# Down projection of experts 0 to 6 with the slots stationary: split operands at 512 columns a product, the last 32 slots in four column groups

**Profile.** One profiled execution on the slowest core, in us unless ns is written; L12 is line 12 of the kernel. 1 busy time (PEld: TensorE's weight loads), 2 busy tenths in 40 slices (PEclk: granted clock), 3 DMA queues, 4 the chain that ended last, 5 costly groups with the idle time before them and its releaser, 6 DMA issues. The chain is left out here.

```text
span 1783.0 us, 29654 instructions
## 1 busy us (share of the span) xinstructions
PE 1721.7 (97%) x12688; PEld 1620.7 (91%) x12688; DVE 591.9 (33%) x950; ACT 477.5 (27%) x852; POOL 255.0 (14%) x323
## 2 busy tenths in 40 slices
PE   7999998999999998899999889999999999999988
PEld 6877998999999997897789869999999999999988
DVE  3444535443344434644345410101011010111355
ACT  5232544222122325431226330101101010101352
POOL 5642221000000003044321120000000000002010
PEclk9999999999999999999999959999999999999999
DMA  5345261222222322223432327686776868667512
GB/s 167 84 87 120 62 225 55 88 99 98 83 88 94 110 74 92 75 72 97 79 97 91 131 105 243 201 289 217 241 248 212 291 199 281 219 236 283 182 34 87
DMA packets 70038, 260.03 MB, mean 146 GB/s; under 512 B 9816, under 2 KB 10336, under 8 KB 69904
## 3 DMA queue, kind: packets, MB, share of 16 engines
q1 hardware_dynamic: 56736, 219.52, 37.2%
q0 software_dynamic: 13184, 38.79, 8.2%
HBM read 237.20 MB, written 21.31 MB: 145 GB/s over the span
## 5 line engine op out<-in xcount | busy, mean ns | idle before, releaser
L685 PE MATMUL lin<-h_hi,whi 128*128 128x260 f32 x1616 | 433.7, 289 | 23.3 <-DVE h_lo L1659 23.3
L685 PE MATMUL lin<-h_lo,whi 128*128 128x260 f32 x1616 | 425.2, 285 | 0.0
L685 PEld LDWEIGHTS lin<-h_hi,whi 128*128 128x128 f32 x1616 | 309.1, 191 | 33.1 <-issue 27.7
L685 PE MATMUL lin<-h_hi,wlo 128*128 128x260 f32 x1616 | 328.4, 285 | 0.0
L685 PE MATMUL lin<-zreg,wreg 128*128 128x160 f32 x2304 | 322.8, 301 | 2.8 <-issue 2.8
L685 PEld LDWEIGHTS lin<-zreg,wreg 128*128 128x128 f32 x2304 | 317.4, 191 | 5.0 <-issue 4.9
L685 PEld LDWEIGHTS lin<-h_lo,whi 128*128 128x128 f32 x1616 | 308.2, 191 | 0.6
L685 PEld LDWEIGHTS lin<-h_hi,wlo 128*128 128x128 f32 x1616 | 252.1, 191 | 0.0
L1656 DVE TENSOR_TENSOR wlo<-wreg,whi 128x1024 fp32r<-128x1024 f32 (+1 forms) x140 | 180.5, 1291 | 92.8 <-ACT whi L1172 90.7
L1172 ACT ACTIVATE whi<-wreg 128x1024 fp32r<-128x1024 f32 (+1 forms) x140 | 152.0, 1089 | 70.8 <-DMA wreg<-in_ffn_w_down 26.8
L685 PE MATMUL lin<-region_b,wreg 128*128 128x160 f32 x1056 | 151.9, 300 | 0.0
(11 more groups left out here) (312 smaller groups left out, 2235.1 us busy)
## 6 DMA issues: line engine op xcount, KB each, us to landing
wreg<-in_moe_w_gate SPq DMA_DIRECT2D x72, 512.0 KB, 4.3
wreg<-in_moe_w_up SPq DMA_DIRECT2D x72, 512.0 KB, 4.4
wreg<-in_moe_w_down SPq DMA_DIRECT2D x48, 704.0 KB, 5.3
wreg<-in_w_in_slabs SPq DMA_DIRECT2D x44, 512.0 KB, 3.6
wreg<-in_ffn_w_gate SPq DMA_DIRECT2D x22, 512.0 KB, 3.4
wreg<-in_ffn_w_up SPq DMA_DIRECT2D x22, 512.0 KB, 3.5
wreg<-in_ffn_w_down SPq DMA_DIRECT2D x16, 704.0 KB, 4.1
ring_more<-in_moe_w_down SPq DMA_DIRECT2D x16, 704.0 KB, 5.5
```

The source lines that it names most:

```text
L685: return nc.tensor.matmul(out, lhsT, rhs, start=start, stop=stop)
```

**Old kernel.**

- median of 3 runs: 1786.06 us (1785.92 to 1787.34)
- the profiled execution's own time: 1784.76 us
- its span in the profile: 1783.0 us
- PE busy: 1721.7 us, 97% of the span
- DVE, ACT, POOL busy: 591.9, 477.5, 255.0 us

**Reference program.**

```
def _swiglu(h, wg, wu, wd):
    return (jax.nn.silu(h @ wg) * (h @ wu)) @ wd

    for e in range(N_EXPERTS):
        y = y + gates[..., e:e + 1] * _swiglu(h, wg[e], wu[e], wd[e]).astype(jnp.float32)
```

**Change tried.** For e = 0 to 6 the down projection changes its roles. For the first 128 slots, a chunk of `gs` (128 channels x 128 slots) becomes the stationary operand and a 128-row slab of `wd` the moving one, in two halves of 512 columns. The output is then rows of slots already, and accumulates over the 11 chunks in two banks of `aux`. Both operands are split: ACT rounds `gs` (`round_gs`) and the weight slab (`round_dw`) to float32r, DVE makes the remainders (`low_gs`, `low_dw`), and PE does three products for each half. The rounded slab `dw` has three places and its remainder two; the first three chunks are rounded and two remainders made ahead, behind the last gate and up slabs (`AHEAD` = 3). For the 32 further slots PE uses plain float32: the 32 slots are stationary, 256 weight columns move, and the four quarters of the 1024 columns go to four groups of 32 PSUM rows of one `lin` bank. This comes in three runs, after chunks 3, 7 and 10, and each is followed by a batch of `slots_in` for the next expert (3, then 3 and 2 chunks). `rows_out`, the copies to `ytb` and the copies of rows per slab are gone for these experts; ACT and DVE copy each half of the 128 rows once and two quarters of the 32 rows each. The ring gets 11 places and the down weights 11 slabs of 512 KB in their own layout (the last expert keeps the old one). Expert 7 keeps the old code. The fallback `experts_by_all`, which isn't run here, and a few semaphores are adapted.

```
-RING = 10
-E_SLABS = 2 * FCH + DC
+RING = 11
+E_SLABS = 3 * FCH
+AHEAD = 3
...
+        with nc.sbuf_tensor("dw", [P, 5, DM], f32r) as dw:
...
+        def gs_part(part, k):
+            return (whi, wlo)[part][:, k // 3, DM + k % 3 * P:DM + (k % 3 + 1) * P]
+        def dw_part(part, n):
+            return dw[:, n % 3 if part == 0 else 3 + n % 2, :]
...
+        def xg_at(k):
+            return aux[:, k // 3 % 2, k % 3 * CAP:(k % 3 + 1) * CAP]
+        def extra_bank(e):
+            return (e * 2 * FCH + 3) % 4
+        def extra(e, j):
+            return lin[CAP2 * j:CAP2 * (j + 1), extra_bank(e), 0:DM // 4]
+        XG_ACT, XG_DVE = (0, 1, 2, 6, 7), (3, 4, 5)
...
# SP
+                            elif e < NE - 1:
+                                src = A["moe_w_down"][0, e, (n - 2 * FCH) * P:(n - 2 * FCH + 1) * P, :]
...
# PE
-                    def rows_out(e, d):
...
+                    def slots_in(e, ks):
+                        for k in ks:
+                            nc.tensor.transpose(xg_at(k)[:, 0:P], xs[:, 0, k * P:(k + 1) * P], ident)
+                        for k in ks:
+                            last = nc.tensor.transpose(xg_at(k)[:, P:CAP], xs[0:CAP2, 1, k * P:(k + 1) * P], ident[0:CAP2, 0:CAP2])
+                        last.then_inc(xg_t, len(ks))
...
                     def slab_slots(e, n, kc, rhs):
...
+                        if n == 1 and e:
+                            pe.wait_ge(ys_act, e)
+                            pe.wait_ge(ys_dve, e)
...
+                    def down(e):
+                        if e:
+                            pe.wait_ge(ys_act, e)
+                            pe.wait_ge(ys_dve, e)
+                        for ks in ((0, 1, 2, 3), (4, 5, 6, 7), (8, 9, 10)):
+                            for k in ks:
+                                n = e * FCH + k
+                                pe.wait_ge(dw_hi, n + 1)
+                                pe.wait_ge(gu_ok, SLICES[0] * GU_P + n + 1)
+                                for a in range(2):
+                                    at = slice(512 * a, 512 * (a + 1))
+                                    mm(aux[:, 2 + a, :], gs_part(0, k), dw_part(0, n)[:, at], k == 0, False)
+                                    mm(aux[:, 2 + a, :], gs_part(1, k), dw_part(0, n)[:, at], False, False)
+                                pe.wait_ge(dw_lo, n + 1)
+                                for a in range(2):
+                                    at = slice(512 * a, 512 * (a + 1))
+                                    last = mm(aux[:, 2 + a, :], gs_part(0, k), dw_part(1, n)[:, at], False, k == FCH - 1)
+                                last.then_inc(yx_t, 1)
+                            pe.wait_ge(dve_out, e * FCH + FCH - 1)
+                            for k in ks:
+                                for j in range(4):
+                                    last = mm(extra(e, j), gs[:, k, P:CAP], ring(2 * FCH + k)[:, DM // 4 * j:DM // 4 * (j + 1)], k == 0, k == FCH - 1)
+                                last.then_inc(moe_done, 1)
+                            if ks[0] == 0:
+                                pe.wait_ge(xs_in, (e + 1) * 32)
+                                slots_in(e + 1, (0, 1, 2))
+                            elif ks[0] == 4:
+                                slots_in(e + 1, (3, 4, 5))
+                                pe.wait_ge(xg_act, DC // 2 + len(XG_ACT) * e + 3)
+                                slots_in(e + 1, (6, 7))
...
# ACT
+                    def round_gs(e, i):
+                        act.wait_ge(dve_out, e * FCH + i + 1)
+                        cp(gs_part(0, i), gs[:, i, 0:P]).then_inc(gu_hi_ok, 1)
+                    def round_dw(e, k):
+                        n = e * FCH + k
...
+                        act.wait_ge(moe_in[k], 16 * 3 * (e + 1))
+                        if n >= 3:
+                            act.wait_ge(yx_t, n - 2)
+                        cp(dw_part(0, n), ring(2 * FCH + k)[:, 0:DM]).then_inc(dw_hi, 1)
...
+                    def rows_act(e):
+                        act.wait_ge(y_stored, e * 32 + 32)
+                        act.wait_ge(yx_t, e * FCH + FCH)
+                        cp(ys0[:, 0:DM // 2], aux[:, 2, :])
+                        act.wait_ge(moe_done, (e + 1) * E_SLABS)
+                        for j in range(2):
+                            last = cp(ys1[0:CAP2, DM // 4 * j:DM // 4 * (j + 1)], extra(e, j))
+                        last.then_inc(ys_act, 1)
...
+                                if i and e < NE - 1:
+                                    round_gs(e, i - 1)
+                                if i >= FCH - AHEAD and e < NE - 1:
+                                    round_dw(e, i - FCH + AHEAD)
...
+                            round_gs(e, FCH - 1)
+                            for k in range(FCH):
+                                if k + AHEAD < FCH:
+                                    round_dw(e, k + AHEAD)
+                                if k == 3:
+                                    slots_act(e + 1, (0, 1, 2))
+                                if k == 7:
+                                    slots_act(e + 1, (6, 7))
+                            rows_act(e)
...
# DVE
+                    def low_dw(e, k):
+                        n = e * FCH + k
+                        dve.wait_ge(dw_hi, n + 1)
+                        if n >= 2:
+                            dve.wait_ge(yx_t, n - 1)
+                        tt(dw_part(1, n), ring(2 * FCH + k)[:, 0:DM], dw_part(0, n).bitcast(f32), ALU.subtract).then_inc(dw_lo, 1)
...
+                                if i and e < NE - 1:
+                                    low_gs(e, i - 1)
+                                if i >= FCH - AHEAD + 1 and e < NE - 1:
+                                    low_dw(e, i - FCH + AHEAD - 1)
...
+                            low_gs(e, FCH - 1)
+                            for k in range(FCH):
+                                if k + AHEAD - 1 < FCH:
+                                    low_dw(e, k + AHEAD - 1)
+                                if k == 7:
+                                    slots_dve(e + 1, (3, 4, 5))
+                            rows_dve(e)
```

More of the change, by code:

```diff
@@ L431, in _ @@
                     for e in range(NE):
-                        for n in range(E_SLABS):
+                        for n in range(E_SLABS if e < NE - 1 else 2 * FCH + DC):
                             m = e * E_SLABS + n
@@ L975, in first_slots_in, with rows_out @@
                         last.then_inc(xg_t, 1)
[L977 to L985, removed]
-                    def rows_out(e, d):
[L989 to L993, removed]
+                    def slots_in(e, ks):
[4 more added lines that the diff above has]
+                        last.then_inc(xg_t, len(ks))
+                    def rows_out(d):
+                        pe.wait_ge((act_out, dve_out)[d % 2], (NE * 2 * FCH + d) // 2 + 1)
+                        if d >= 2:
+                            pe.wait_ge(ys_dve, NE - 1 + d - 1)
                         nc.tensor.transpose(aux[:, 2 + d % 2, 0:P], ytb[:, d % 2, 0:P], ident)
@@ L1069, in experts_by_slots @@
                                     combine(n // 2 - 6)
-                            pe.wait_ge(dve_out, (e * E_SLABS + 2 * FCH) // 2 - 1)
-                            for d in range(DC):
-                                slab_slots(e, 2 * FCH + d, FCH, gs)
-                                if e + 1 < NE:
-                                    slots_in(e + 1, d)
-                                if d:
-                                    rows_out(e, d - 1)
-                                if e == NE - 1 and d >= 2:
-                                    put(d - 2)
-                        rows_out(NE - 1, DC - 1)
+                            if e < NE - 1:
+                                down(e)
+                        pe.wait_ge(dve_out, NE * FCH - 1)
+                        for d in range(DC):
+                            slab_slots(NE - 1, 2 * FCH + d, FCH, gs)
+                            if d:
+                                rows_out(d - 1)
+                            if d >= 2:
+                                put(d - 2)
+                        rows_out(DC - 1)
                         project_p(1, 0)
@@ new lines, in experts_by_slots @@
+                            round_gs(e, FCH - 1)
+                            for k in range(FCH):
+                                if k + AHEAD < FCH:
[5 more added lines that the diff above has]
+                            rows_act(e)
+                        log_exp_table()
@@ new lines, in experts_by_slots @@
+                        for d in range(DC):
+                            if d in (4, 6):
+                                split(ple_base(1), ple_base(1) % 2, d // 2 - 2, DC)
+                            if d >= 3:
+                                square_acc7(d - 3)
+                            if d:
+                                rows7_act(d - 1)
```

(7 more changed lines are left out.)

214 lines of the change are left out of this document (104 added, 110 removed).

**Estimate beforehand.** PE, busy for 97% of the span, was taken as the bound. Per expert 14.5 + 4.75 + 1.0 + 2.5 + 0.2 = 23.0 against 29.6 us, 46 less in seven: 1786.06 - 46 = 1740, range 1728 to 1778.

**Outcome.** Change in run time: -2.6%.

| | before | after |
|---|---|---|
| median of the comparison | 1786.70 us (4 runs, 1785.92 to 1791.21) | 1742.18 us (4 runs, 1739.54 to 1743.75) |
| profiled execution | 1784.76 us | 1741.73 us |
| its span | 1783.0 us | 1740.0 us |

The ratio is 0.9744, with a 95% interval of 0.9724 to 0.9765. The forecast was 1740.

The account below looks back on a forecast made before the run.

Parts of the forecast that it names:

- Main products: Down projection of the first 128 slots: 66 float32r products of 512 columns at 0.220 us, 14.5 us an expert (14.2 to 15.6).
- The 32 further slots: Down projection's 88 float32 instructions of 256 columns: four column groups run side by side, 4.75 us an expert instead of 19.0.
- rival without overlap: Products of the 32 further slots in 32-row column groups don't overlap: 7.6 us lost per expert, 1839 us; chance 0.08.
- Visits: Start and exit of each run of column-group products: 0.33 us, three times an expert, 1.0 us.
- Transposes: `slots_in` keeps its 16 transposes in batches of 3, 3 and 2: 2.5 us an expert (1.8 to 3.8).
- DVE: Remainders keep pace with PE barely, only chunk 2 late: 0.2 us an expert allowed, up to 1.
- Row copies: Copies of output rows that the next expert's slab 1 waits for: no cost while under slab 0's 2.17 us.
- Clock: Rival: the 23 us run at 1.2 GHz, some 16 us lost per expert, 1855 us; chance 0.04.
- Transfers: Weight slabs requested in bursts, SP's queue holding only slabs needed later, DMA share 0.79: no cost.
- two groups at a time: Rival for the 32 further slots: only two column groups overlap, 9.5 us, 1.9 saved per expert, 1773 us; chance 0.17.

Follow-up runs that it names:

- the runs with fewer groups: Changed kernel with the four quarters of the 32 further slots in two column groups (1777.25 and 1772.03 us, two stream orders) or in one (1839.41 us).
- the run with 256 columns: Changed kernel with the main products in quarters of 256 columns, 132 float32r products an expert instead of 66 of 512; 1740.03 us.
- the one with two groups in turn: Changed kernel with the four quarters in two column groups, both quarters of one group first in the stream, then both of the other; 1772.03 us.

**Why the prediction was right.**

The sum was 23.0 us for what stood in place of 29.6; the chain gives 70.88 - 48.01 = 22.87 (48.01 is gate and up alone, the x352 link of the runs with fewer groups; the prediction had 47.81). Term by term:

- *Main products.* Predicted 66 x 0.220 = 14.5. Measured 5.51 / 24 = 0.2296 each, 15.15 us. The term was mis-sized in the step that takes half the float32 slope (0.418 ns) for a column and reads 0.011 us of the 260-column product as a fixed cost that "512 columns would hide": the run with 256 columns shows 0.443 ns a column and 2.7 ns fixed. The upper bound, 0.1198 scaled by the columns (0.236), was nearer.
- *The 32 further slots.* Predicted 4.75 by reading as a queue for each group. Measured 4.75: 11 x 0.432. The runs with two groups and one give 4.70 and 14.18 more, against 4.75 and 14.26 by turns, and the time of the rival without overlap, 1839, is what the kernel with one group took.
- *Visits.* Predicted 0.33 each, 1.0. Measured (1.86 + 1.86 + 1.43 - 4.75) / 3 = 0.13 each, 0.40.
- *Transposes.* Predicted 2.5. The links of `slots_in` sum to 2.16, and the first main products behind each batch come 0.2 us late (5.72 and 4.33 us, against 5.51 and 18 x 0.2296 = 4.13): 2.57 in all.
- *DVE.* Predicted 0.2 late. Measured none, with 0.44 to spare, but with one chunk less ahead 1.16: the step "DVE barely" holds.
- *Row copies.* Predicted nothing under slab 0. PE goes from the last visit into slab 0 and slab 1 without a wait, and the 32x256 copies end at 1566.88, 1.0 us after slab 0's start at 1565.88.
- *Clock.* 1.00 in the stage, so this rival didn't occur. Its price was added up wrongly: 23 us at half the clock are 46, 16.4 more than the 29.6 of before, and seven times that on top of 1786 is 1901; the prediction put it on top of 1740.

So the sum is right within 0.13 us partly because errors cancel: +0.65 for the main products against -0.6 for the visits and -0.2 for DVE. Seven experts gave 45.3 of the 46.

The step that failed outright is *Transfers*: "SP's queue then holds only slabs that are needed later ... Nothing, then." True for PE's weights, for which no down stage waits. But in expert 7 the same DMA engines carry a gather that is needed at once, and the slabs for later slow it: asked for one or four slabs later, they take the step between the combinations from 8.35 us to 5.53 and 5.22. From expert 7 on 3.6 us were not foreseen, of which the wait is 2.4; how much of that is the eleventh place's is open, as said above. The 3.6, with the 0.7 that the experts fell short, less 1.3 of scatter ahead of them, are the 3.0 us between the forecast's 46 and the 43.0 of the profiled executions.

On the rival "two groups at a time" the runs decide plainly. With only two groups in use the time was 1777 and 1772, near its forecast of 1773, and with four it was 1742. The Trainium skill ("TensorE: Matmul & The Clock Gate", section "Part 3: Packing small matmuls — row/col tiling") has matmuls start in strict program order. The visit of two groups one after the other, 3.60 us where that order would give about 5.2 by the estimate above, does not agree with it, nor does the visit of 32 instructions in four groups, 1.86 us where the prediction had 3.46 for that order: an instruction whose group is free passes several that wait for another group.

**What to carry to other kernels.**

Count work in column groups as turns of the fullest group: four groups of 32 cost what one costs, and with two groups the order in the stream made no difference, so a narrow product should be cut into as many independent pieces as there are groups. When a change moves when buffers come free, follow the earlier transfers to the next place where something is awaited at once (a gather, a first load), also past the stage that was changed; asking one slab later was worth 1.3 to 4.2 us there, against the two profiles of the changed kernel (from the third combination to the 60 products behind the last one). And a sum that comes out right is checked term by term, since two terms here were off by as much as 0.6 us in opposite directions.

**What was not expected of the hardware.**

- Float32r products cost 0.448 ns a column at 512 columns (0.2296 us) and 0.454 at 256 (0.1162, from the longer period), at the full granted clock. One float32 instruction of 256 columns takes 0.216 us, 0.84 a column, so a float32 product, which is two of these, costs 1.68 ns a column, and its three float32r products 1.34: a fifth less.
- Going back to full-width products costs 0.2 us behind a batch of transposes; start and exit of a visit to column groups cost 0.13 together.
- The clock. In the stretch of `put` products behind expert 7 PE waits for about 2 us, and behind that wait the clock falls in some profiles and not in others. Windows there of the changed kernel, then of the one with one slab later:

```profile
1663.00:1666.00 3.00, 0.92 (x8) 0.71 (x7) 2.71 (x4) 1.99 (x3) 0.00 (x0) 1.00 0.04 11
1666.00:1669.00 3.00, 3.00 (x15) 2.80 (x15) 0.74 (x1) 0.60 (x1) 0.00 (x0) 0.63 0.03 5
```

```profile
1659.00:1662.00 3.00, 1.10 (x9) 0.89 (x9) 2.71 (x4) 1.61 (x3) 0.00 (x0) 1.00 0.04 11
1662.00:1665.00 3.00, 3.00 (x20) 2.77 (x20) 0.35 (x1) 0.86 (x2) 0.00 (x0) 1.00 0.00 0
```

PE's wait is 2.08 us in the one and 1.90 in the other, and on the chain the 20 products behind it take 5.1 us (2.19 + 2.90) against 3.5 (1.71 + 1.75). Four of the fourteen profiles stay at the full clock there: the three with later slabs, one of them with a wait of 2.17 us, and the one with two groups in turn, which has the gather's wait as well. In windows of 1 us the clock behind the wait is 0.50 in the changed kernel (from 1667 to 1670), the 1.2 GHz level. It costs 1.6 us. What decides it is open: that the later slabs have a part in it is neither shown nor excluded. The wait ahead of combine(3) goes both ways too: of the eight profiles that wait 1.44 to 3.90 us there, three take 1.94 us for the eight products behind it and five take 1.06.
